# Moving the residual add of a hybrid diffusion trunk from VectorE to GpSimd

## The diff under test

The residual add r_x1 = r_x + r_gy leaves `gated` (VectorE) and becomes the first step of `residual` (GpSimd), with the waits it had. It gets one wait more, for the scaling of the tile before (r_xn), which reads r_x1 and which VectorE's own order had kept ahead of the add. For the first tile of a layer `residual` comes in GpSimd's program after the gains and variances of tile 2 and tile 3 of the order.

```diff
             def gated(kind, n):
...
                     tt(r_gy[:, half * 512:(half + 1) * 512], bank[:, 5 + half, :],
                        gate_row[:, 0, kind, half * 512:(half + 1) * 512]).then_inc(sem["r_gy"], 1)
-                dve.wait_ge(sem["r_gy"], by("r_gy", n))
-                dve.wait_ge(sem["r_x_in"], by("r_x_in", n))
-                dve.wait_ge(sem["r_xst"], before("r_xst", n))
-                dve.wait_ge(sem["r_ss"], before("r_ss", n))
-                tt(r_x1, r_x, r_gy, ALU.add).then_inc(sem["r_x1"], 1)
...
             def residual(n):
+                pool.wait_ge(sem["r_gy"], by("r_gy", n))
+                pool.wait_ge(sem["r_x_in"], by("r_x_in", n))
+                pool.wait_ge(sem["r_xst"], before("r_xst", n))
+                pool.wait_ge(sem["r_xn"], before("r_xn", n))
+                pool.wait_ge(sem["r_ss"], before("r_ss", n))
+                pool.sem_inc(tick, 1)
+                tt(r_x1, r_x, r_gy, ALU.add).then_inc(sem["r_x1"], 1)
                 rstd(0, 1, 2, "r_ss", "r_rv2", "r_rs2", "r_xn", n)
```

## The program it belongs to

```python
y, states = mixer_block(h, s0, rope, lb_all[l], l, p)      # y = concat(y_hg, y_ssd, y_ret) @ w_out[l]
x = x + g1 * y
h = rms_norm(x, p["norm2_g"][l]) * (1 + sc2) + sh2
x = x + g2 * expert_choice_ffn(h, p["w_router"][l], p["w_gate"][l], p["w_up"][l], p["w_down"][l])
```

## Baseline

| | before |
|---|---|
| median of 3 runs | 3017.45 us (3017.23 to 3023.09) |
| time of the profiled execution | 3017.23 us |
| its span in the profile | 3015.4 us |
| PE busy | 2627.6 us (87%) |
| PEld busy | 1926.1 us (64%) |
| DVE busy | 1304.7 us (43%) |
| POOL busy | 658.9 us (22%) |
| ACT busy | 626.5 us (21%) |
| mean granted TensorE clock | 0.932 of full speed |

### One profiled run, no edit

One profiled execution on the slowest core, in us unless ns is written; L12 is line 12 of the kernel. 1 busy time (PEld: TensorE's weight loads), 2 busy tenths in 40 slices (PEclk: granted clock), 3 DMA queues, 4 the chain that ended last, 5 costly groups with the idle time before them and its releaser, 6 DMA issues.

```text
span 3015.4 us, 43349 instructions
## 1 busy us (share of the span) xinstructions
PE 2627.6 (87%) x16508; PEld 1926.1 (64%) x16508; DVE 1304.7 (43%) x2728; ACT 626.5 (21%) x1291; POOL 658.9 (22%) x752
## 2 busy tenths in 40 slices
PE   2899979999899199999769997999999956999991
PEld 0355566665555199999725554766655536999991
DVE  1255544556775612222105555455577753221221
ACT  0233322221211012212113333112221101212211
POOL 0000005444542012112100000344454401211211
PEclk9999979999899599999979998999999977999996
DMA  7433322212443568777383331312144354877754
GB/s 262 172 120 111 105 89 89 75 72 83 169 151 106 189 207 296 275 267 269 100 294 106 108 110 62 123 72 79 65 176 149 118 188 140 288 271 269 269 200 140
DMA packets 221276, 485.36 MB, mean 161 GB/s; under 512 B 26414, under 2 KB 82430, under 8 KB 218622
## 3 DMA queue, kind: packets, MB, share of 16 engines
q1 hardware_dynamic: 207678, 432.61, 40.1%
q0 software_dynamic: 11264, 37.76, 4.9%
q10 hardware_dynamic: 2192, 13.11, 1.1%
HBM read 399.78 MB, written 88.36 MB: 162 GB/s over the span
## 4 chain that ended last, share of the span: by engine, by line
PE 77%; DVE 10%; DMA 3%; issue 3%; ACT 3%; POOL 1%; SPq 1%; POOLq 1%; DVEq 0%; ACTq 0%
PE bank L774 21%; PE bank L807 17%; PE bank L818 9%; PE bank L781 7%; PE bank L745 6%; PE bank L867 6%; DVE work L1440 5%; PE bank L959 3%; ACT work L1157 3%; PE bank L897 2%; DMA work<-x_d 1%; PE bank L882 1%; PE bank L1079 1%; DMA work<-in_w_ada_dram 1%; POOL work L1928 1%
## 5 line engine op out<-in xcount | busy, mean ns | idle before, releaser
L774 PE MATMUL bank<-work 128*128 128x512 f32 (+1 forms) x1728 | 731.3, 571 | 10.6 <-ACT work L1157 6.0
L1157 ACT ACTIVATE work<-bank 128x256 f32<-128x256 f32 (+6 forms) x710 | 285.2, 435 | 1188.5 <-PE bank L807 318.3
L774 PEld LDWEIGHTS bank<-work 128*128 128x128 f32 x1728 | 316.9, 191 | 324.7 <-issue 287.7
L807 PE MATMUL bank<-work 128*128 128x144 f32 x4096 | 513.0, 288 | 2.2 <-DVE work L1440 2.2
L807 PEld LDWEIGHTS bank<-work 128*128 128x128 f32 x4096 | 509.3, 192 | 3.0 <-issue 2.4
L745 PE MATMUL bank<-cst,work 128*128 128x128 f32 (+3 forms) x1920 | 255.1, 282 | 224.4 <-DVE work L1890 87.9
L1440 DVE TENSOR_TENSOR work<-work 128x256 f32<-128x256 f32 (+3 forms) x629 | 364.4, 608 | 181.2 <-PE bank L959 99.3
L745 PEld LDWEIGHTS bank<-cst,work 128*128 128x128 f32 (+3 forms) x1920 | 213.9, 143 | 273.1 <-DVE work L1890 88.7
L1157 ACT ACTIVATE work<-work 128x256 f32<-128x256 f32 (+3 forms) x247 | 169.0, 685 | 796.0 <-DVE work L1440 483.5
L1440 DVE TENSOR_TENSOR work<-bank,work 128x144 f32<-128x144 f32 (+2 forms) x218 | 90.2, 420 | 513.6 <-ACT work L1157 502.3
L867 PE MATMUL bank<-work 128*128 128x512 f32 x576 | 263.2, 611 | 5.2 <-ACT work L1157 3.0
(11 more groups left out here) (150 smaller groups left out, 2175.8 us busy)
## 6 DMA issues: line engine op xcount, KB each, us to landing
work<-in_w_gate_dram SPq DMA_DIRECT2D x32, 2048.0 KB
work<-in_w_up_dram SPq DMA_DIRECT2D x32, 2048.0 KB
work<-in_w_down_dram SPq DMA_DIRECT2D x32, 2048.0 KB
work<-in_w_ada_dram SPq DMA_DIRECT2D x32, 1024.0 KB, 5.8
work<-x_d SPq DMA_DIRECT2D x45, 512.0 KB, 4.0
work<-sum_d SPq DMA_DIRECT2D x18, 1024.0 KB, 5.3
work<-in_w_ada_dram SPq DMA_DIRECT2D x4, 4096.0 KB, 18.5
work<-in_w_in_dram SPq DMA_DIRECT2D x8, 2048.0 KB, 19.5
```

The source lines that it names most:

```text
L774: mm = pe.matmul(bank[:, bk, 0:w.shape[-1]], h[:, ch, :], w[:, ch, :], start=(ch == 0), stop=(ch == DC - 1))
L807: mm = pe.matmul(bank[:, 4 + f, o:o + CAP_S + CAP_P], w[:, ch, f * P:(f + 1) * P], e_xt[:, ch, :], start=(ch == 0), stop=(ch == DC - 1))
L1157: return act.activation(out, in_, func, **kw)
```

## Measured

The kernel now needs 0.67% more time.

| | before | after |
|---|---|---|
| median | 3017.45 us | 3037.37 us |
| lowest to highest of 5 | 3014.97 to 3023.09 | 3030.22 to 3046.39 |
| ratio to before, 95% interval | 1 | 1.0067 [1.0044, 1.0091] |
| profiled execution: time, span | 3017.23, 3015.4 us | 3042.23, 3040.4 us |
| PE, DVE, POOL busy | 2627.6, 1304.7, 658.9 us | 2630.6, 1315.6, 700.0 us |

The kernel is 0.67% slower, about 20 us. VectorE lost 18 adds of 1.23 us and is busy for 11 us more, not 22 us less. In the page after, the first part shows it: engine, busy us, share, instructions.

The account below looks back on a forecast made before the run. TensorE was taken to set the pace, with VectorE level. Middle turns 2.8, first tile 1.3 and last tile 1.2 us made 5.3 a layer, 10.6 in two, taken as 9: 3026 us, 8 times in 10 between 3017 and 3035.

Parts of the forecast that it names:

- the collision: VectorE and GpSimd hold each other up: 0.7 us in each of four loop turns, 1.3 us at the first tile.
- VectorE and GpSimd hold each other up in the middle turns: In four mixing turns a layer that also step a state back, the scaling ends 0.7 us later: 2.8 us.
- The first tile: At a layer's first tile the add waits behind GpSimd's variances and meets VectorE where TensorE already waits: 1.3 us.
- The last tile: At a layer's last tile add, squares, root, scaling and turn are one chain that nothing hides: 1.2 us.
- The turns between have slack: The mixing stage's other turns, before the last tile, lose nothing to the moved add; no cost was counted.
- Some of it may be absorbed: Over the whole kernel, the summed loss of 10.6 us in two layers was taken as 9 us.

## Looking back

### Why the prediction was wrong

The prediction named the right places and the right sign, and fell short in size: 3026 us (3017 to 3035) against 3037.37 us, +9 us against about +20. The steps that failed are the price of the collision (0.7 us in each of four loop turns and 1.3 us at the first tile, where 1.23 and 2.3 us came), a drop of TensorE's clock that the sum did not have (1.68 us a layer), and a deduction of 1.6 us for losses that might be absorbed.

**The main cause of the measured loss** is that GpSimd's add and VectorE's operations with two operands in SBUF keep each other out. With the add on GpSimd, VectorE's second multiplication of the pair behind the gate took 3.25 us in place of 1.23: it lost 2.0 us, which is more than the 1.23 us add that VectorE had given up. At the first tile of a layer it was the first multiplication of the pair, 3.30 us for 1.25. Runs that differ mainly in this add show it. A middle turn is the interval between two of TensorE's transposes of scaled rows, in the four loop turns of a layer that also step a state back:

| what is added, and where | middle turn | kernel |
|---|---|---|
| almost nothing: 8 of 1024 columns on GpSimd | 20.32 us | 3012.28 us |
| the same 8 columns, ready 3.9 us late, behind a power over 128x16 elements | 20.31 us | 3017.97 us |
| the sum on VectorE (before) | 20.63 us | 3017.45 us (3018.01 beside the other runs) |
| the sum on GpSimd (the change) | 21.86 us | 3037.37 us |
| the sum on VectorE and an unused add on GpSimd | 22.27 us | 3034.13 us |

Lateness costs a middle turn nothing that can be seen (its price, 5.7 us between the first two rows, lies at the last tile of each layer), an add of full width on GpSimd costs a middle turn 1.5 us and more even where no one needs the result, and the whole relief to be had on VectorE was 0.3 us a turn, since TensorE no longer waited for it there.

The Trainium skill, "SBUF — State Buffer", section "Who interferes with whom", says that a VectorE instruction with two SBUF inputs contends with a GpSimd instruction that reads SBUF, and that one with at most one SBUF input, outside the 2-port modes, does not. The trace agrees on both: 3.25 us for the multiplication of two SBUF operands, and 1.29 us before and after for the two 512-wide multiplications that read PSUM. The Trainium skill, in the section "Summary: rules for kernel authors" of the same page, has the second of the two to issue blocked until the first finishes. For the add that is what is seen, in either order; a GpSimd power over 128x16 elements that was busy for 3.69 us left VectorE's multiplications beside it at 1.22 us, also where the power had begun first, and there the measurement decides.

Step by step:

- *VectorE and GpSimd hold each other up in the middle turns: right, undersized.* 0.7 us a turn was foretold, from rows in which four adds beside GpSimd's work had averaged 2.12 us; 21.86 - 20.63 = 1.23 us came. The meeting with the two multiplications alone made VectorE 0.77 us later (2.0 us lost, one add fewer). GpSimd's gains and state step were pushed 1.2 us later, not some 2, and the two 512-wide adds beside them took 2.63 us for 2.16 (0.46 us with the gap). The scaling behind them, on which the estimate had also put a cost, did not change (1.63 and 1.64 us). Four turns in two layers: 9.8 us, not 5.6.
- *The first tile: right place, undersized.* 1.3 us was foretold for an add that comes late and meets VectorE. The multiplication that met it lost 2.05 us, the scaling 0.89, the 512-wide adds gained 0.60; the transpose of its rows came 2.32 us later, and TensorE's wait went from 1.40 to 3.71 us. In two layers 4.6 us, not 2.6.
- *A step that the prediction did not have: the clock.* Right after that wait the granted clock was 0.56, and the next turn took 1.68 us longer than its neighbours, 23.53 us against 21.85, in both layers: 3.4 us. With the first and the last tile's add back on VectorE this turn took 21.86 us. On the other side one late projection in each layer that had run slowly before (8.71 and 8.83 us) took 7.13 us, which made the late intervals 1.6 and 1.7 us shorter; what moved that stretch was not tried.
- *The last tile: right.* 1.2 us was foretold, 1.29 us came, as one chain with nothing to hide it: 2.6 us in two layers.
- *The turns between have slack: right.* None of the late intervals grew.
- *"Some of it may be absorbed": wrong.* The sum of 10.6 us was lowered to 9. The two stages grew by 8.60 and 8.48 us, 17.1 in all (9.8 + 4.6 + 3.4 + 2.6 - 3.3), and nothing behind them took any of it back.

With the change made for seven of the nine tiles alone, the first and the last left on VectorE, the kernel took 3027.78 us: about 10 us for the middle turns and 10 for the two ends, give or take 4 by the spread of those runs. Some 3 us of the median's 20 lie outside the two stages and are within the spread of the runs (3030 to 3046 us); their cause stays open.

### What to carry to other kernels

Before work goes from VectorE to GpSimd, look at what VectorE does next: if it reads two SBUF operands, it may have to wait out the moved operation, as it did with an add over 128x1024 elements, and the move can cost VectorE more than it frees (here 2.0 us for 1.2). Follow every GpSimd operation behind the moved one as well, since each is pushed onto another partner. And where the bottleneck engine already waits a little, ask whether a longer wait will drop its clock, and add that to the price.

### What the runs showed of the hardware

- A GpSimd operation's busy time says little about what it does to VectorE: an add over 128x1024 elements held back a multiplication by about 2.0 us, a power over 128x16 elements (2.91 us alone, 3.69 us when released during a multiplication) by nothing (1.22 us).
- It works the other way too: in the run with 8 columns GpSimd's add over 128x8 took 0.99 us when released during one of VectorE's multiplications, and in the run with the power ahead of it 0.20 us, when VectorE was reading PSUM.
- After 3.71 us of idling TensorE came back at a granted clock of 0.56, and the turn took 1.68 us longer; the waits of 1.32 us in the middle turns left it at 1.00. In the kernel before, a projection behind an idle stretch of 0.74 us ran at 0.57, and in the kernel after, behind the same 0.74 us, at 1.00.
